# A two-layer hybrid backbone with routed experts: shared down products in the experts' stage, the experts' sums added in the next norm, the output stored by tile

### What is the reference?

```python
def moe_ffn(h, ...):
    scores = sigmoid(h @ router_w)                  # 64 experts, 8 groups
    # the best 4 groups by their two best scores, then the best 8 experts of a token
    w = w / sum(w) * ROUTED_SCALE
    shared = (silu(h @ sh_gate) * (h @ sh_up)) @ sh_down
    return routed_experts(h, idx, w, w_gate, w_up, w_down) + shared

def hybrid_layer(x, cx, ...):
    ...
    x = x + mx[2] * (concatenate([y_glob, y_conv, y_win, y_rec], -1) @ w_out)
    tokens = modulate(rms_norm(x, norm2_g), mx[3], mx[4])
    f = moe_ffn(tokens, ...)
    x = x + mx[5] * f          # the gate row mx[5] (mc[5] for context tokens)
```

### What was edited?

Three things.

1. The shared expert's down products and their additions to `x_res` leave `route` and open `experts` (`shared_down`, `add_shared`), among the first blocks' tables. The chain for the blocks beyond the plan goes there too: it stands ahead of block 2's hidden values, its matmul in block 3, its copies ahead of block 4. The stage `route` no longer asks for weights ahead; all four buffers are filled by the experts' stage. `sh_hid`, `sh_down` and `sorted` live through both stages.
2. The stage `combine` of layer 0 is gone. `norm_rows` of layer 1 loads the sums, three tiles in flight, makes the gate row anew and does the same three DVE operations a tile, after its four rows and before its loop over tiles. `w_in` is asked for behind the sums.
3. After layer 1 one stage adds and stores: each tile's store is issued when the tile has been added.

```diff
@@ route_and_share @@
-                sp.wait_ge(listed_early, 1)
-                for j in range(2):
-                    load_gate_up(sp, A, layer, r, first_uses(layer)[j], r["w_gu"][j], ahead)
-                    load_down(sp, A, layer, r, first_uses(layer)[j], r["w_down"][j], ahead)
-
+                sp.wait_ge(down_in, 16)
                 sp.wait_ge(zeroed, 2 * 16 * (tiles + 1))
-                sp.wait_ge(ahead, 16 * 6)
...
+                pe.wait_ge(placed, 1)
+                nc.tensor.matmul(ps_c[:, 2 * E:3 * E], indices[:, :], perm[0:E, :], start=True, stop=True)
+                nc.tensor.matmul(ps_c[:, 3 * E:4 * E], tallies[:, :], perm[0:E, :], start=True, stop=True).then_inc(ordered, 1)
...
+                dve.wait_ge(ordered, 1)
+                o(v.tensor_copy(r["expert"][:, 0:E], ps_c[0:1, 2 * E:3 * E]))
+                o(v.tensor_copy(r["sorted"][:, :], ps_c[:, 2 * E:4 * E]))
                 if NSPAN > 1:
                     hidden_values(1)
-
-                dve.wait_ge(gates, NSPAN)
-                for n in range(len(jobs) // 2):
-                    add_results(n)
@@ routed_experts, SP and ACT @@
-                for n in range(2, N_EXP - 1):
+                for n in range(N_EXP - 1):
...
-                for n in range(2, NW):
+                for n in range(NW):
                     load_down(act, A, layer, r, ORDER[n], w_down[n % NW], dn_in[n % NW])
@@ routed_experts, DVE @@
+                def add_shared(n):
+                    i, h = jobs[n]
+                    x, s = g["x"][:, i, h * BANK:(h + 1) * BANK], 0 if i < NTX else 1
+
+                    dve.wait_ge(sh_done, n + 1)
+                    if n >= 2:
+                        dve.wait_ge(sh_added, n - 1)
+                    v.tensor_tensor(tmp[:, n % 2, :], ps_y[:, h * BANK:(h + 1) * BANK], gate[:, s, h * BANK:(h + 1) * BANK], ALU.mult).then_inc(sh_scaled, 1)
+                    dve.wait_ge(sh_scaled, n + 1)
+                    v.tensor_tensor(x, x, tmp[:, n % 2, :], ALU.add).then_inc(sh_added, 1)
...
-                for b in range(SEEK):
-                    find(b)
-                    place_in(b)
+                find(0)
+                find(1)
+                place_in(0)
+                find(2)
+                place_in(1)
+                for n in range(2):
+                    add_shared(n)
+                place_in(2)
                 find(SEEK)
+                for n in range(2, len(jobs)):
+                    add_shared(n)
+                o(v.memset(ones[:, :], 1.0))
                 for b in range(NB):
+                    if b == EXTRAS_AT:
+                        find_extras()
+                    if b == EXTRAS_AT + 2:
+                        list_extras()
@@ routed_experts, PE @@
+                def shared_down(n):
+                    i, h = jobs[n]
+                    if n >= 2:
+
+                        pe.wait_ge(sh_scaled, n - 1)
+                    for a in range(2):
+                        last = nc.tensor.matmul(ps_y[:, h * BANK:(h + 1) * BANK], r["sh_hid"][:, a, i * P:(i + 1) * P],
+                                                r["sh_down"][:, a, h * BANK:(h + 1) * BANK], start=(a == 0), stop=(a == 1))
+                    last.then_inc(sh_done, 1)
+
-                for b in range(SEEK):
-                    slots_of(b)
+                slots_of(0)
+                slots_of(1)
+                shared_down(0)
+                shared_down(1)
+                slots_of(2)
+                for n in range(2, 8):
+                    shared_down(n)
                 turn(0)
+                for n in range(8, len(jobs)):
+                    shared_down(n)
                 for b in range(NB):
                     gate_up(b)
...
+                    if b == EXTRAS_AT + 1:
+
+                        pe.wait_ge(extras, 1)
+                        nc.tensor.matmul(ps_up[:, 0:2 * MAX_EXTRA], ones[:, :], dg[:, :, :].rearrange("p a b -> p (a b)"), start=True, stop=True).then_inc(listed, 1)
@@ norm_rows @@
+                for i in range(tiles if has_sums else 0):
+                    if i >= NY:
+
+                        sp.wait_ge(added, i - NY + 1)
+                    for j in range(2):
+                        at = j * (TOK + P) + i * P
+                        sp.dma_start(y[:, i % NY, j, :], sums[at:at + P, :]).then_inc(y_in[i % NY], 16)
+                for c in range(2):
+                    sp.dma_start(w_first[:, c, :, :], w_in_chunk(A, layer, c)).then_inc(ahead, 16)
...
+                    if has_sums:
+
+                        act.wait_ge(added, i + 1)
                     nc.scalar.activation(sq[:, :], x[:, i, :], ACT.Square, accum_out=ss[:, i:i + 1]).then_inc(squared, 1)
...
+                def add_experts(i):
+                    s, two = 0 if i < NTX else 1, y[:, i % NY, :, :]
+
+                    dve.wait_ge(y_in[i % NY], 32 * (i // NY + 1))
+                    nc.vector.tensor_tensor(two[:, 0, :], two[:, 0, :], two[:, 1, :], ALU.add).then_inc(both, 1)
+                    dve.wait_ge(both, i + 1)
+                    dve.wait_ge(gates, streams)
+                    nc.vector.tensor_tensor(two[:, 0, :], two[:, 0, :], gate[:, s, :], ALU.mult).then_inc(gated, 1)
+                    dve.wait_ge(gated, i + 1)
+                    nc.vector.tensor_tensor(x[:, i, :], x[:, i, :], two[:, 0, :], ALU.add).then_inc(added, 1)
@@ combine_and_store @@
+                for i in range(tiles):
+
+                    sp.wait_ge(added, i + 1)
+                    sp.dma_start(out[0, i * P:(i + 1) * P, :], x[:, i, :]).then_inc(stored, 16)
```

More of the change, by code:

```diff
@@ L224, in build @@
                 out_and_norm(nc, A, g, layer, h_dram)
[L225 to L231 removed]
+            moe(nc, A, g, layer, h_dram, y_dram, out)
 def prologue(nc, A, g):
@@ new lines, in norm_rows @@
+        pr = es.enter_context(nc.psum_tensor(f"row_ps0_{layer}", [P, 2, 2 * BANK], F32))
+        pt = es.enter_context(nc.psum_tensor(f"hT_ps0_{layer}", [P, 2, 2 * BANK], F32))
+        NY = 3
+        later = g["pt"][:, :, :].rearrange("p t n -> p (t n)")
+        y = later[:, 0:NY * 2 * D].rearrange("p (t j d) -> p t j d", t=NY, j=2)
+        gate = later[:, NY * 2 * D:(NY + 1) * 2 * D].rearrange("p (s d) -> p s d", s=2)
+        names = "ahead gain_in spread rows spread_gate own squared varied rooted h_ready turned kept y_in0 y_in1 y_in2 gates both gated added"
@@ L369, in _ @@
+        with stage(nc, f"norm0_{layer}", names) as (block, ahead, gain_in, spread, rows, spread_gate, own, squared, varied, rooted, h_ready, turned, kept,
+                                                    y_in0, y_in1, y_in2, gates, both, gated, added):
+            y_in = (y_in0, y_in1, y_in2)
             @block.sync
@@ L404, in _ @@
             def _(act):
+                for s in range(streams if has_sums else 0):
+                    act.wait_ge(spread_gate, s + 1)
+                    nc.scalar.activation(gate[:, s, :], pt[:, s, :], ACT.Copy).then_inc(gates, 1)
                 for i in range(tiles):
@@ L428, in _ @@
                     nc.vector.tensor_copy(add[:, s, :], pr[:, (streams + s) % 2, :]).then_inc(rows, 1)
+                for i in range(tiles if has_sums else 0):
+                    add_experts(i)
+                if has_sums:
+                    dve.wait_ge(added, tiles)
                 dve.wait_ge(squared, tiles)
@@ L1619, in route_and_share @@
     NSPAN = len(SPANS)
-    jobs = [(i, h) for i in range(tiles) for h in range(2)]
     with ExitStack() as es:
@@ L2007, in arrived @@
             def arrived(n):
[L2009 removed]
+                return n // NW + 1
             @block.sync
             def _(sp):
[L2013 removed]
+                for n in range(N_EXP - 1):
                     if n >= NW:
@@ L2357, in _, with combine_and_store @@
                     last.then_inc(more_slots, 1)
-def combine(nc, A, g, layer, y_dram, gate):
+def combine_and_store(nc, g, layer, y_dram, gate, out):
     x = g["x"]
@@ L2364, in combine @@
     with ExitStack() as es:
-        y = es.enter_context(nc.sbuf_tensor(f"cb_y_{layer}", [P, 2, NT, D], F32))
-        with stage(nc, f"combine{layer}", "in0 in1 in2 in3 in4 in5 own") as (block, *arrived, own):
+        y = es.enter_context(nc.sbuf_tensor(f"cb_y_{layer}", [P, 2, tiles, D], F32))
+        with stage(nc, f"combine{layer}", "in0 in1 in2 in3 own added stored") as (block, *arrived, own, added, stored):
             @block.sync
```

212 lines of the change are left out of this document (83 added, 129 removed).

### What did one profiled run look like?

How to read it: one execution, slowest core, us unless ns; L and a number is a source line. 1 busy time by engine, 2 the same in 40 slices (tenths; PEclk the granted TensorE clock), 3 DMA queues, 4 the chain that set the end, 5 groups by cost and what they waited for, 6 DMA issues and landing times. The chain is left out here.

```text
span 3107.4 us, 32368 instructions
## 1 busy us (share of the span) xinstructions
PE 2597.5 (84%) x11060; PEld 1439.4 (46%) x11061; DVE 1188.8 (38%) x2591; ACT 716.8 (23%) x1111; POOL 544.7 (18%) x348
## 2 busy tenths in 40 slices
PE   5999857678979999999997599867686988888884
PEld 2578434435534444444444258534443433433442
DVE  3557659632432222222221557657434211111112
ACT  2123542311012222222221214532110211111220
POOL 0014006200012222222221004115000111212120
PEclk7999988788989999999998699978688999999997
DMA  6110015323159899999995411015234799999995
GB/s 204 43 54 28 1 37 182 112 75 121 55 204 322 243 309 381 369 358 360 339 353 129 123 55 54 1 59 163 61 139 178 264 383 379 379 361 377 372 365 155
DMA packets 194087, 632.84 MB, mean 204 GB/s; under 512 B 40821, under 2 KB 104821, under 8 KB 143113
## 3 DMA queue, kind: packets, MB, share of 16 engines
q1 hardware_dynamic: 143530, 401.63, 34.3%
q0 software_dynamic: 32832, 101.22, 13.8%
q10 hardware_dynamic: 17568, 127.93, 10.3%
HBM read 569.89 MB, written 79.17 MB: 209 GB/s over the span
## 5 line engine op out<-in xcount | busy, mean ns | idle before, releaser
L2176 DVE TENSOR_TENSOR ex_sig<-ex_sig,ex_ps_g 128x256 f32<-128x256 f32 x111 | 46.8, 421 | 1043.7 <-ACT ex_sig L2213 1043.7
L2281 PE MATMUL ex_ps_g<-moe_w_gu,ex_rowsT 128*128 128x512 f32 x704 | 313.5, 599 | 2.6 <-ACT ex_rowsT L2193 2.2
L2055 POOL DMA_INDIRECT expert_sums<-ex_res,ex_at_out x111 | 176.0, 1585 | 712.0 <-DMA expert_sums<-ex_res,ex_at_out 380.2
L538 PE MATMUL p_ps<-w_in_t,rowsT 128*128 128x256 f32 x1056 | 230.8, 380 | 3.7 <-PE p_ps L538 3.0
L2205 ACT ACTIVATE ex_res<-ex_ps_y,ex_wt 128x1024 f32<-128x1024 f32 x111 | 123.7, 1114 | 447.4 <-issue 255.4
L2044 POOL DMA_INDIRECT ex_rows<-h_rows,ex_at_in x113 | 138.6, 1226 | 449.1 <-DVE ex_at_in L2133 415.5
L538 PEld LDWEIGHTS p_ps<-w_in_t,rowsT 128*128 128x128 f32 x1056 | 199.6, 190 | 35.2 <-issue 8.6
L2281 PEld LDWEIGHTS ex_ps_g<-moe_w_gu,ex_rowsT 128*128 128x128 f32 x704 | 132.1, 193 | 153.4 <-issue 149.8
L540 PE MATMUL p_ps<-rowsT,w_in_t 128*128 128x512 f32 (+1 forms) x544 | 189.7, 509 | 5.7 <-PEq L166 3.7
L2276 PE MATMUL ex_ps_g<-moe_w_gu,ex_rowsT 128*64 128x512 f32 x496 | 164.2, 634 | 33.7 <-DMA ex_w_gu<-in_exp_w_up 21.0
L2213 ACT ACTIVATE ex_sig<-ex_ps_g 128x256 f32<-128x256 f32 x111 | 42.7, 385 | 603.9 <-PE ex_ps_g L2281 369.0
(11 more groups left out here) (386 smaller groups left out, 3903.4 us busy)
## 6 DMA issues: line engine op xcount, KB each, us to landing
moe_w_gu<-in_exp_w_gate SPq DMA_DIRECT2D x64, 1024.0 KB, 11.4
moe_w_gu<-in_exp_w_up SPq DMA_DIRECT2D x64, 1024.0 KB, 18.4
moe_w_down<-in_exp_w_down ACTq DMA_DIRECT2D x60, 1024.0 KB, 11.0
rec_w_mod<-in_w_mod SPq DMA_DIRECT2D x80, 512.0 KB, 4.7
ex_w_gu<-in_exp_w_gate SPq DMA_DIRECT2D x32, 1024.0 KB, 10.2
ex_w_down<-in_exp_w_down ACTq DMA_DIRECT2D x32, 1024.0 KB, 11.5
ex_w_gu<-in_exp_w_up SPq DMA_DIRECT2D x32, 1024.0 KB, 16.9
rowsT<-in_exp_w_gate SPq DMA_DIRECT2D x32, 1024.0 KB, 14.9
```

Of the source, the lines that this page charges most:

```text
L538: last = nc.tensor.matmul(ps[:, n % 8, 0:width], hT[:, k, t0:t0 + P], w[:, c % 2, k, :], start=(k == 0), stop=(k == KT - 1))
L2055: pool.indirect_dma_start(out=y_dram[:, :], out_offset=bass.IndirectOffsetOnAxis(ap=at_out[:, b, :], axis=0), in_=res[:, b % 2, :], in_off ...
L2281: last = nc.tensor.matmul(ps_g[:, 0:2 * HID], rowsT[:, k * P:(k + 1) * P], w[:, :, k, :], start=(k == 0), stop=(k == KT - 1))
```

### What were the times without the change?

| | us |
|---|---|
| timed runs | 3110.03, 3118.54, 3118.87 (median 3118.54) |
| the profiled execution, its own time | 3109.16 |
| its span, on which all times below stand | 3107.4 |
| TensorE busy in the span | 2597.5 (84%) |
| DVE busy | 1188.8 (38%) |
| mean DMA rate over the span | 204 GB/s |
| layer 0: routing opens, experts open, combine opens, norm opens, projections open | 755.7, 870.7, 1706.2, 1734.5, 1763.8 |
| layer 1: routing opens, experts open, combine opens, store opens | 2304.6, 2385.8, 3079.8, 3100.0 |

### What was expected?

TensorE bounds layer 0's experts, the weight stream layer 1's, both set by when the first gate_up begins. 22.0 + 18.9 + 3.7 + 4.0 = 48.6 us off 3109.2 gives 3060.6, or 3069.9 from the median; forecast 3065, range 3049 to 3087.

### What happened to the run time?

Change in run time: -1.7%.

The changed kernel takes 3060.97 us (median of 3063.1, 3054.75, 3058.85 and 3064.13); the kernel before, beside it, 3115.07. The ratio is 0.9825, 95% interval 0.98 to 0.9849. The prediction said 3065 (3049 to 3087), faster. It was right in sign and size, and in the mechanism of both experts' stages and of the store.

What follows compares the result with a forecast made beforehand.

Steps and rivals of the forecast that it cites:

- Layer 0: Layer 0's routing and experts' start: routing stage ends 33.1 us earlier, first gate_up ends 22.4 earlier; 22.0 us gained.
- The return at the start of the experts: Layer 0's experts' opening: work moved there delays gate_up(0) to 31.7 us after the stage opens, instead of 19.6.
- Layer 1: Layer 1's routing and experts' start: first gate_up ends 18.9 us earlier and the weight stream follows; 18.9 us gained.
- S + 25.0: Layer 1's gate_up(0) start, predicted at 25.2; S is when the experts' stage opens (POOL's memset of ex_rows).
- The norm: Layer 0's sums added in the next norm: first wait and one boundary saved; 3.7 us gained, between 1.5 and 5.
- T + 11: Norm's four rows done 11 us after T, the opening of the work after layer 0's experts; bounds 10 and 12.8.
- The store: Program's end: output stored by tile, last 0.5 MB store taken at 3.0 us; 4.0 us gained, bounds 0.4 and 4.4.
- The cover of the chain: Ahead of block 2: the extras' 7.4 us chain fits DVE's 8.3 us idle gap with 0.9 us over.
- Half clock throughout: Experts' start: TensorE stays at half clock through the shared products; only 15.1 us gained, 3094 us; chance 8%.
- The gather behind the backlog: Experts' start: first rows' gather served behind queued weights, delaying turn(0) by 7.7 and 9 us; 3077 us; chance 8%.
- A slower stream of layer 1: Layer 1's experts: weights move below 377 GB/s, each per cent costing 5.8 us; at 10%, 3119 us; chance 3%.

Runs made afterwards that it cites:

- the spread products: Changed kernel with four shared down products ahead of the first gate_up, the rest one per block from block 5 on; 3055.62 us, ratio 0.9822.
- the run with two chains: Changed kernel with the chain for the extras run a second time at the same place; 3061.17 us beside the changed kernel's 3054.29.
- without products in the way: Changed kernel with the shared down products and their additions left out; no whole time given, first gate_up at 20.7 and 20.3 us after the experts' stage opens.

### Why was the prediction right, and where its terms were off?

**The sum.** Predicted 48.6 us, of which the profiled pair shows 46.1, the means of the profiles by stretches 24.1 + 22.0 + 2.3 + 4.3 = 52.7, and the timed medians 54.1. So the sum was 4 to 6 us too small: two terms fell short by 2 and 3 us, and the norm's was 1.4 too large, which hid a part of that.

**Layer 0: 22.0 predicted, 24.0 measured.** The routing stage was to end 33.1 us earlier. In the first pair it was 31.2, but between profiles that had the same granted clock there (115.0 and 81.4, 0.83 in both) 33.6, and by the means 34.1. The two copies at its end took 0.21 and 0.27 us, 0.48 with what I had put at 0.6. The return at the start of the experts was right within 1 us in the profiled execution (30.8 against 31.7; 30.6 to 32.0 in others). By the means the start of `gate_up(0)` behind the opening is 11.9 us later than before, it takes 1.6 us less (8.61 and 7.03), and what follows is 0.3 shorter: 34.1 − 11.9 + 1.6 + 0.3 = 24.1, where the prediction had 33.1 − 12.1 + 1.4 − 0.4. Half of the 2 us is the routing stage, the rest lies within what these stretches vary by.

**Layer 1: 18.9 predicted, 22.0 measured.** Both events that the term stands on came as said: the stage opened 22.8 us earlier after the routing stage's opening (23.4), and `gate_up(0)` began at S + 25.0 (25.2). By the means the end of `gate_up(0)`, counted from the routing stage's opening, moved by 18.7 us, and the prediction had 18.9. What I can't account for is the 3.3 us behind it, which the prediction put at nothing, and the profiles of the old code spread by 9 us there. The pause of the DMA engines did not go, it moved. In the changed kernel:

```profile
2376.00:2380.00 4.00, 3.54 (x23) 2.23 (x22) 2.56 (x11) 1.73 (x3) 0.82 (x1) 1.00 0.77 313
2380.00:2388.00 8.00, 8.00 (x29) 4.09 (x28) 1.86 (x10) 1.41 (x2) 0.43 (x1) 1.00 0.22 63
...
2440.00:3000.00 560.00, 492.24 (x1944) 222.81 (x1944) 97.50 (x415) 110.03 (x159) 109.10 (x78) 0.93 1.01 372
```

The share falls to 0.22 (it is the figure before the last) while the four buffers are full, from S + 34 on, as the prediction had it (2396 with the stage opening at 2362.4); the fifth load was issued at S + 53.8 (2416 there, S + 53.6). So the stream is restarted by the first products in both kernels. That the start still sets the end is shown by the spread products: 6.8 us earlier at `gate_up(0)`, some 6 us at the end.

**The norm: 3.7 predicted, 2.3 measured (2.0 in the first profile).** The step that failed is the choice of T + 11 for the four rows, between 10 with a rising clock and 12.8 without. The clock did not rise:

```profile
1689.50:1697.50 8.00, 7.91 (x19) 0.50 0.87 300
1697.50:1705.50 8.00, 2.76 (x8) 0.50 0.39 160
```

TensorE was busy for 7.91 of the first 8 us and stayed at 0.50. Ahead of it lay an idle stretch of 11.4 us. The trace of the kernel before could have said so: there the same rows, behind 39.48 us of idle time, go at one speed from the first eight records to the last eight, and the granted clock over both is 0.50.

```profile
1734.58 3.79 PE L338 MATMUL row_ps<-mods,cst 2*128 2x512 f32 x8 [39.48 <-PEq L166]
1740.38 3.78 PE L338 MATMUL row_ps<-mods,cst 2*128 2x512 f32 x8 [2.02 <-DVE mul_row L425]
```

At half clock throughout the rows were done at T + 12.0, so the 12.8 for that case was 0.8 too late. In the last transposes I missed another 0.9 us: the last eight records took 1.97 us, at half clock, where they took 1.10 before. The other pieces, the square, the table load and the root, came within 0.1. ACT loads the table of the root's function in 1.28 us, and the root began 0.01 us behind it. The Trainium skill ("ScalarE: Activation LUTs", section "What ACT_TABLE_LOAD costs") has the same 1283 ns for the load, and about 1.38 us more for a drain; the trace agrees with the first and shows none of the second here.

**The store: 4.0 predicted, 4.3 measured.** A store of 0.5 MB lands in 2.6 us at the least and 3.8 at the median of four; 3.0 was assumed for the last.

**The cover of the chain: 0.9 us predicted, 0.66 measured.** Right, and the run with two chains shows what lies behind the edge.

**The rivals.** Half clock throughout: against it stands the window from 854 us on, at 1.00. The gather behind the backlog: from its issue to the first transpose it took 10.7 us before (876.52 to 887.18), and without products in the way 11.8 (layer 0) and 12.4 (layer 1), with twice the bytes queued; with four products it was 11.7 (layer 0) and 11.1 (layer 1). Before, layer 1 had 10.8. So the backlog goes with 0.3 to 1.7 us and not 8, and in the changed kernel they are hidden behind the products. A slower stream of layer 1: 372 GB/s between 2440 and 3000, where it was 377 at another place of the stage, and the stretch from the first `gate_up` to the end did not get longer. The median against the profiled execution: I put 3065 between 3060.6 and 3069.9. That 3060.97 falls on the lower end is luck: the 3060.6 stood on a fast execution of the kernel before (3109.2, where its median is 3115.07) and on a gain 5.5 us smaller than the timed one.

### What carries over to other kernels?

When a stage opens with a transfer that its first large product needs, look there for a place for work that is ready: in layer 0 of the changed kernel twelve products moved there cost about 5 us instead of 21, and they also brought TensorE to full clock for what followed. In a stage where the engine is never idle the same work costs its whole length wherever it stands, so how much to put up front is decided for each layer by who sets its pace; that is how these traces read, and the timed runs did not tell the versions apart. And for gains under 10 us, cut profiles at events and compare stretches of several executions: here they showed 2.3 and 4.3 us that whole-kernel medians of a dozen runs could not tell from nothing.

### What did the runs show of the hardware?

- In the norm TensorE, idle for 11.4 us, was then busy for 7.91 of 8 us with the spreading of rows and stayed at half clock (0.50). At the start of layer 0's experts, among the shared products, it went from 0.50 over 0.78 to 1.00 between 846 and 858 us. What makes the difference was not tried.
- 2104 instructions of the same code took 530.7 to 542.2 us, in step with a granted clock of 0.90 to 0.88. In the three profiles of the changed kernel they took 540.1, 533.5 and 530.7 us at spans of 3061.3, 3061.0 and 3047.1, so they are a large part of the spread between executions and not all of it.
- Idle waiting has a price beyond its length: after 8.73 us of it the first 16 records took 10.16 us. With four products ahead they took 7.13 us where the wait was 1.55 us (layer 1), and 9.97 where it was 3.12 (layer 0).
